# Hybrid attention and RG-LRU layer on eight cores: affine steps of the layer norm behind the next tile's first sums, last tile centred into another buffer and stored in quarters

## Chip, cores and metric

One Trainium2 chip, eight cores that all run the same program, each on its own prompt stream and on two of the sixteen sample streams. The metric is the device time in microseconds (us) of the slowest core. Before the change it is 947.53 us (median of 3 runs, 946.94 to 947.53).

## What is computed

```python
def _layer_norm(y, g, b):
    mu = jnp.mean(yf, axis=-1, keepdims=True)
    var = jnp.mean(jnp.square(yf - mu), axis=-1, keepdims=True)
    return ((yf - mu) * lax.rsqrt(var + LN_EPS) * g + b)

z = x @ W_in + b_in        # split: q | k | v | attn gate | lru input | lru gate
o_attn = sliding-window attention with sinks and ALiBi, in chunks of 64
h      = RG-LRU over a width-4 causal convolution
u = concat([o_attn * silu(g_attn), h * silu(g_lru)], axis=-1)
y = _layer_norm(DEEPNORM_ALPHA * x + u @ W_out, ln_g, ln_b)
```

A core has 2048 prompt rows and 2 x 32 sample rows of width 2048 (D). Beside y it returns key and value windows, convolution tails and LRU states.

## The kernel before, in words

The program is written by engine: one function for each queue, with semaphores between them, and every engine works through its list in order. There are two passes (p = 0 and 1) of 1024 prompt rows; pass 1 also has the 64 sample rows. In a pass the input projection comes first, in blocks of 128 columns (order: x0 K0 g0 q0 q1 x1 ...). A block of pass 1 is three groups of 512, 256 and 320 rows, with 16 matmuls each (`ip_half`, L523), in three PSUM banks used in turn; ScalarE moves a group out (`group`), and only then can a group three places later use its bank. Attention and LRU steps are laid between the blocks by a table that the change does not touch.

Then comes the output projection with the layer norm, over tiles of 128 rows: NTILE is 8 in pass 0 and 9 in pass 1, whose last tile has the 64 sample rows. A tile t has four column groups cg of 512, of 16 matmuls each (`y_part`, L689), and uses PSUM banks 0 to 3 (t even) or 4 to 7 (t odd), so tile t+2 waits until ScalarE has read the banks' tile t (`ysq_a`, L899). Tile t lives in buffer `yy[:, t % 4, :]`, where SyncE has loaded the rows of x (`xr_load`). VectorE does for each tile, in its `for t` loop:

- four sums (L1173): alpha * x + PSUM into yy, with the row sum into `lnst`
- two small operations (L1178, L1181) that make minus the mean
- `tail(t - 1)`: centre (L1156), (y - mean) * gamma over 2048 columns in place, and shift (L1161), y * scale + beta in place
- the reciprocal (L1186) of the root that ScalarE made for tile t: ScalarE squares the centred y over 2048 columns (L899), then takes the root (L902)

After the loop comes `tail` of the last tile, whose shift is in two halves (`store_parts`). SyncE stores a tile when its shift is done (L1302), waits for the store to land, and loads the rows of tile t+4 into the same buffer. At the end of pass 0 the buffers yy, gamma and beta share their place with what pass 1 needs, so three things wait for all stores of pass 0: ScalarE before it moves the third group of K0 (L775), GpSimd before it loads the gate weights and then the weights of block q1 (L1213, L1196), and SyncE before it loads biases. ScalarE's first work of pass 1, moving x0 out (L791), stands behind its root of tile 7.

Of the kernel before, what the change touches and what calls it, by code (L numbers as in the profile page):

```python
# [10 lines left out]
ALU = mybir.AluOpType  # L11
# [3 lines left out]
D = 2048  # L15
# [14 lines left out]
NTILE = [8, 9]  # L30
# [253 lines left out]
def build():  # L284
# [16 lines left out]
    yp = dout("yp", [SEQ, D]); ys = dout("ys", [2 * NS, D])  # L301
# [51 lines left out]
    lnst = sb("lnst", [128, 4, 8], F32)  # L353
# [40 lines left out]
    lng = sb("lng", [128, D], F32)  # L394
    lnb = sb("lnb", [128, D], F32)
    yy = sb("yy", [128, 4, D], F32)
# [20 lines left out]
    y_out = [Sig(nc, "y%d_stored" % i) for i in range(4)]  # L417
# [45 lines left out]
    yrt_a = Sig(nc, "y_root")  # L463
    rs_d = Sig(nc, "y_scale")
    tail_d = Sig(nc, "y_affine")
# [287 lines left out]
    def prog_act(e):  # L753
        def group(p, blk, gi):
# [4 lines left out]
            if blk == "q0" and gi == 0 and p == 1:  # L759
                for s, n in zip(y_out, STORES):  # L760
                    e.wait_ge(s.sem, 16 * n)
# [7 lines left out]
            if blk[0] == "K":  # L769
                j = num(blk)  # L770
                if p == 1 and gi == 2 and j == 0:
                    for s, n in zip(y_out, STORES):
                        e.wait_ge(s.sem, 16 * n)
# [132 lines left out]
    def prog_dve(e):  # L906
# [189 lines left out]
        n = sk_d.on(e.tensor_scalar(out=sk8[:], in0=nsk, scalar1=8.0, scalar2=None, op0=ALU.mult))  # L1096
# [5 lines left out]
        n = lam_d.on(e.tensor_scalar(out=lam[:, 2, :], in0=lam0, scalar1=-1.0, scalar2=None, op0=ALU.mult))  # L1102
# [5 lines left out]
        n = lam_d.on(e.tensor_tensor(out=lam[:, 1, :], in0=lam[:, 1, :], in1=lam[:, 2, :], op=ALU.add))  # L1108
        e.wait_ge(lam_d.sem, n)
        n = lam_d.on(e.tensor_scalar(out=lamc[:], in0=lam[:, 1, :], scalar1=-4.0, scalar2=None, op0=ALU.mult))  # L1110
        e.wait_ge(lam_d.sem, n)

        for p in range(2):
            nun = len(UNITS[p])
            for st in STEPS[p]:
                kind = st[0]
                if kind == "pad":
                    if (p, st[1]) != (1, 0):
                        pad(p, st[1])
                elif kind == "ev" and st[1][0] in "ga":  # L1120
                    gate(p, st[1], st[2])
                elif kind == "v":
                    if st[1] == 0 and p == 0:
                        e.wait_ge(ev_a.sem, 2 * KOUT)
                        pt_set.on(e.memset(PS[:, 3:8, :].rearrange("p a b -> p (a b)"), 0.0))
                    if st[1] == 0 and p == 1:
                        e.wait_ge(ysq_a.sem, 8)
                        pt_set.on(e.memset(PS[:, 5, :], 0.0))
                    v_move(p, st[1])
                elif kind == "ck":  # L1130
                    ck_move()
                elif kind == "kout":
                    kout()
                elif kind == "L":
                    lru(p, st[1], st[2])
                elif kind == "S":
                    biased(p, st[1])
                elif kind == "V":
                    normed(p, st[1])
                elif kind == "O" and PL.oev[(p, st[1])][0] == "d":  # L1140
                    o_gated(p, st[1])
            if p == 0:
                e.wait_ge(pv_mm.sem, PL.un_end[0])
                e.wait_ge(st_mm.sem, PL.un_end[0])
                e.tensor_copy(out=KT[:, :, 0:128], in_=KT[:, :, NPP:NPP + 128])
                hist_d.on(e.tensor_copy(out=V[:, 0, :, :], in_=V[:, 8, :, :]))
            else:
                e.wait_ge(ost_tr.sem, 1)
                e.tensor_copy(out=ost[:, 0:512], in_=PS[0:12, 6, :])
                ost_d.on(e.tensor_copy(out=ost[:, 512:1024], in_=PS[0:12, 7, :]))  # L1150

            def tail(t):
                nr, yb, k = rows_of(p, t), t % 4, 8 * p + t
                if t == 0:
                    e.wait_ge(ln_in.sem, 32 * (p + 1))
                n = tail_d.on(e.scalar_tensor_tensor(out=yy[0:nr, yb, :], in0=yy[0:nr, yb, :], scalar=lnst[0:nr, yb, 5:6],  # L1156
                                                     in1=lng[0:nr, :], op0=ALU.add, op1=ALU.mult))
                e.wait_ge(tail_d.sem, n)
                e.wait_ge(rs_d.sem, k + 1)
                for lo, hi in store_parts(p, t):  # L1160
                    tail_d.on(e.scalar_tensor_tensor(out=yy[0:nr, yb, lo:hi], in0=yy[0:nr, yb, lo:hi],  # L1161
                                                     scalar=lnst[0:nr, yb, 7:8], in1=lnb[0:nr, lo:hi], op0=ALU.mult,
                                                     op1=ALU.add))

            for t in range(NTILE[p]):
                nr, yb, k = rows_of(p, t), t % 4, 8 * p + t
                e.wait_ge(xr_in[yb].sem, 16 * (2 * p + t // 4 + 1))
                if k >= 4:
                    e.wait_ge(tail_d.sem, TAILS[k - 4])
                for cg in range(4):  # L1170
                    e.wait_ge(y_mm.sem, PL.ym[(p, t, cg)])
                    part = yy[0:nr, yb, cg * 512:(cg + 1) * 512]
                    n = yev_d.on(e.scalar_tensor_tensor(out=part, in0=part, scalar=ALPHA, in1=PS[0:nr, (t % 2) * 4 + cg, :],  # L1173
                                                        op0=ALU.mult, op1=ALU.add, accum_out=lnst[0:nr, yb, cg:cg + 1]))
                if p == 0 and t == 7:
                    pad(1, 0)
                e.wait_ge(yev_d.sem, n)
                n = mu_d.on(e.tensor_reduce(out=lnst[0:nr, yb, 4:5], in_=lnst[0:nr, yb, 0:4], axis=AX.X, op=ALU.add,  # L1178
                                            negate=True))
                e.wait_ge(mu_d.sem, n)  # L1180
                n = mu_d.on(e.tensor_scalar(out=lnst[0:nr, yb, 5:6], in0=lnst[0:nr, yb, 4:5], scalar1=1.0 / D, scalar2=None,  # L1181
                                            op0=ALU.mult))
                if t >= 1:
                    tail(t - 1)
                e.wait_ge(yrt_a.sem, k + 1)
                n = rs_d.on(e.reciprocal(out=lnst[0:nr, yb, 7:8], in_=lnst[0:nr, yb, 7:8]))  # L1186
            e.wait_ge(mu_d.sem, 2 * (8 * p + NTILE[p]))
            tail(NTILE[p] - 1)


    def prog_pool(e):
# [13 lines left out]
        for p in range(2):  # L1205
# [3 lines left out]
            else:  # L1209
                wload(1, 3)  # L1210
                for s, n in zip(y_out, STORES):
                    e.wait_ge(s.sem, 16 * n)
# [38 lines left out]
    def prog_sp(e):  # L1251
        c_const.on(e.dma_start(out=cst[:], in_=cst_d), 16)

        def rows(p, t, d_p, d_s):
            return d_p[p * NPP + t * 128:p * NPP + (t + 1) * 128, :] if t < 8 else d_s

        for p in range(2):
            if p == 1:
                for s, n in zip(y_out, STORES):
                    e.wait_ge(s.sem, 16 * n)  # L1260
# [37 lines left out]
            for t in range(NTILE[p]):  # L1298
                parts = store_parts(p, t)
                for q, (lo, hi) in enumerate(parts):  # L1300
                    e.wait_ge(tail_d.sem, TAILS[8 * p + t] - len(parts) + q + 1)
                    y_out[t % 4].on(e.dma_start(out=rows(p, t, yp, ys)[:, lo:hi], in_=yy[0:rows_of(p, t), t % 4, lo:hi]),  # L1302
                                    16)
                if p == 1 and t == 0:
                    e.wait_ge(ost_d.sem, 1)
                    st_out.on(e.dma_start(out=hp, in_=ost[0:1, :]), 16)
                    st_out.on(e.dma_start(out=cvp, in_=ost[1:4, :]), 16)
                    for s in range(2):
                        st_out.on(e.dma_start(out=hs[s:s + 1, :], in_=ost[4 + 4 * s:5 + 4 * s, :]), 16)
                        st_out.on(e.dma_start(out=cvs[s], in_=ost[5 + 4 * s:8 + 4 * s, :]), 16)  # L1310
                if t + 4 < NTILE[p]:
                    e.wait_ge(y_out[t % 4].sem, 16 * (p * STORES[t % 4] + t // 4 + 1))
                    xr_load(t + 4)
# [1 line left out]
        e.wait_ge(win_out.sem, 16 * 4)  # L1315
        e.wait_ge(k_out.sem, 16 * 3)
        e.wait_ge(v_out.sem, 16 * 3)
        e.wait_ge(y_out[0].sem, 16 * (STORES[0] + 4))
        for s, n in zip(y_out[1:], STORES[1:]):
            e.wait_ge(s.sem, 16 * (n + 2))  # L1320

    prog_pe(nc.tensor)
    prog_act(nc.scalar)
# [5 lines left out]

def store_parts(p, t):  # L1330

    return [(0, D // 2), (D // 2, D)] if t == NTILE[p] - 1 else [(0, D)]

TAILS = list(itertools.accumulate(1 + len(store_parts(p, t)) for p in range(2) for t in range(NTILE[p])))

STORES = [sum(len(store_parts(0, t)) for t in range(8) if t % 4 == b) for b in range(4)]


def rows_of(p, t):
    return 128 if t < 8 else 2 * NS
# [115 lines left out]
```

## Time and profile before

| | |
|---|---|
| median of 3 runs | 947.53 us |
| the profiled execution | 948.46 us |
| its span, first to last instruction, slowest core (core 7) | 947.4 us |
| spans of the eight cores | 940.5 to 947.4 us |
| PE busy | 888.9 us (94%) |
| DVE (VectorE) busy | 574.0 us (61%) |
| ACT (ScalarE) busy | 522.9 us (55%) |
| mean granted TensorE clock, core 7 | 0.986 |

The trace is of core 7 unless a row says otherwise; times in it count from the span's start. A timeline row gives start, duration, engine, line of the kernel, operation, output and inputs, how many instructions are merged, and in brackets how long the engine sat idle before and who released it. The profiled execution lies 1.1 us above its own span and 0.9 us above the median.

### The profile page before, as it was taken

What the parts mean: (1) busy time and instruction counts of PE and PEld (TensorE: products, weight loads), DVE (VectorE), ACT (ScalarE), POOL (GpSimd) and SP (SyncE); (2) the same over time, 40 slices, a digit from 0 to 9 for tenths busy, and PEclk for the clock granted to TensorE, in tenths of its full rate; (3) what the DMA queues carried; (4) which work ended last, traced back from release to release, by engine and by line L of the source; (5) the groups of instructions that cost most, each with busy time, mean ns of one, the idle gap of its engine ahead of it and who ended that gap; (6) DMA issues with size and microseconds to landing.
All of it is one profiled execution on the core that took longest, in us unless ns stands there. A gap on an engine that the chain in (4) does not pass through costs nothing.

```text
span 947.4 us, 17336 instructions; the slowest of 8 cores (940.5 to 947.4 us)
## 1 busy us (share of the span) xinstructions
PE 888.9 (94%) x5928; PEld 480.6 (51%) x5928; DVE 574.0 (61%) x1082; ACT 522.9 (55%) x886; POOL 71.4 (8%) x137
## 2 busy tenths in 40 slices
PE   4789999999999989999989999999999997999993
PEld 1235655444554534444556866666666655444441
DVE  1025578777788722746715486777879786055655
ACT  0055579987978902212273479698897986031221
POOL 9000010000000040000020000000000000000000
PEclk9999999999999989999999999999999999999997
DMA  9998066634344299996596224232223223964423
GB/s 123 162 185 146 11 102 99 103 45 74 62 57 61 39 178 238 231 227 177 184 160 98 42 35 74 46 68 46 48 44 68 46 45 68 200 238 164 162 84 111
DMA packets 27069, 103.06 MB, mean 109 GB/s; under 512 B 4188, under 2 KB 7388, under 8 KB 20648
## 3 DMA queue, kind: packets, MB, share of 16 engines
q0 software_dynamic: 19920, 60.33, 41.6%
q1 hardware_dynamic: 7064, 41.62, 12.6%
q8 instruction: 50, 0.82, 0.3%
q14 instruction: 35, 0.29, 0.1%
HBM read 144.53 MB, written 18.14 MB: 172 GB/s over the span
## 4 chain that ended last, share of the span: by engine, by line
PE 76%; DVE 7%; DMA 6%; issue 5%; ACT 4%; POOL 2%; DVEq 0%; ACTq 0%; POOLq 0%; SPq 0%
PE p_PS L523 38%; PE p_PS L689 25%; DMA s_wb<-win 5%; PE p_PS L642 3%; PE p_PS L536 3%; PE p_PS L668 2%; PE p_PS L617 2%; PE p_PS L580 1%; ACT s_P L857 1%; DMA yp<-s_yy 1%; DVE s_yy L1156 1%; PE p_PS L681 1%; POOL s_w L1203 1%; POOL s_xT L1200 1%; DVE s_gA L921 1%
## 5 line engine op out<-in xcount | busy, mean ns | idle before, releaser
L523 PE MATMUL p_PS<-s_xT,s_wb 128*128 128x512 bf16 (+2 forms) x2528 | 465.5, 340 | 7.2 <-DMA s_wb<-win 3.4
L523 PEld LDWEIGHTS p_PS<-s_xT,s_wb 128*128 128x128 bf16 x2528 | 239.7, 98 | 198.0 <-issue 13.4
L899 ACT ACTIVATE p_PS<-s_yy,s_lnst 128x2048 f32<-128x2048 f32 (+1 forms) x17 | 33.5, 1972 | 216.0 <-DVE s_lnst L1181 216.0
L689 PE MATMUL p_PS<-s_woB,s_uT 128*128 128x512 bf16 (+1 forms) x544 | 130.4, 388 | 4.3 <-ACT p_PS L899 4.3
L689 PE MATMUL p_PS<-s_woA,s_uT 128*128 128x512 bf16 (+1 forms) x544 | 126.2, 379 | 0.0
L1173 DVE SCALAR_TENSOR_TENSOR s_yy<-s_yy,p_PS 128x512 f32<-128x512 f32 (+1 forms) x68 | 44.9, 683 | 115.2 <-PE p_PS L689 100.2
L857 ACT ACTIVATE s_P<-s_ssc,s_negm 128x193 bf16<-128x193 f32 (+3 forms) x272 | 100.3, 449 | 9.2 <-DVE s_osb L1056 8.8
L689 PEld LDWEIGHTS p_PS<-s_woB,s_uT 128*128 128x128 bf16 (+1 forms) x544 | 54.4, 100 | 71.8 <-issue 11.3
L689 PEld LDWEIGHTS p_PS<-s_woA,s_uT 128*128 128x128 bf16 (+1 forms) x544 | 53.6, 99 | 63.8
L1196 POOL DMA_DIRECT2D s_wb<-win x62 | 33.0, 542 | 654.7 <-PE p_PS L523 643.3
L913 DVE SCALAR_TENSOR_TENSOR s_gbuf<-s_tA,s_gbuf 128x512 f32<-128x512 f32 (+2 forms) x40 | 23.8, 598 | 91.7 <-ACT s_gbuf L800 91.3
L868 ACT COPY s_PTs<-p_PS 128x1024 bf16<-128x1024 bf16 x68 | 68.7, 1011 | 9.2 <-PE p_PS L642 8.8
L1034 DVE TENSOR_TENSOR s_ssc<-p_PS,s_bias 128x768 f32<-128x768 f32 (+2 forms) x68 | 62.5, 919 | 10.0 <-PE p_PS L617 9.9
L1039 DVE TENSOR_REDUCE s_nmx<-s_ssc 128x4 f32<-128x768 f32 (+2 forms) x68 | 62.7, 922 | 7.7 <-DVE s_ssc L1034 0.9
L966 DVE SCALAR_TENSOR_TENSOR s_xc<-s_xl,s_cst,s_xc 128x1024 f32<-128x1024 f32 (+1 forms) x48 | 63.3, 1318 | 3.4
L798 ACT ACTIVATE s_tA<-p_PS,s_bth 128x512 f32<-128x512 f32 (+2 forms) x80 | 48.7, 608 | 25.7 <-PE p_PS L523 22.1
L642 PE MATMUL p_PS<-s_identb,s_P 128*128 128x128 bf16 (+1 forms) x528 | 48.3, 222 | 0.8 <-ACT s_P L857 0.7
L506 PE MATMUL p_PS<-s_xT,s_w 128*128 128x512 bf16 x128 | 31.8, 393 | 18.1 <-DMA s_xT<-xt 18.0
L791 ACT ACTIVATE s_xl<-p_PS,s_cst 128x512 f32<-128x512 f32 (+1 forms) x32 | 19.7, 625 | 50.8 <-PE p_PS L506 40.9
L642 PEld LDWEIGHTS p_PS<-s_identb,s_P 128*128 128x128 bf16 (+1 forms) x528 | 34.2, 103 | 16.4 <-issue 2.5
L1161 DVE SCALAR_TENSOR_TENSOR s_yy<-s_yy,s_lnst,s_lnb 128x2048 f32<-128x2048 f32 (+2 forms) x19 | 40.2, 2125 | 3.1 <-DVE s_yy L1156 3.1
L1156 DVE SCALAR_TENSOR_TENSOR s_yy<-s_yy,s_lnst,s_lng 128x2048 f32<-128x2048 f32 (+1 forms) x17 | 39.8, 2341 | 3.6 <-DMA s_lnb<-lnb 3.6
(133 smaller groups left out, 861.1 us busy)
## 6 DMA issues: line engine op xcount, KB each, us to landing
s_wb<-win POOLq DMA_DIRECT2D x62, 512.0 KB, 6.3
s_yy<-xp SPq DMA_DIRECT2D x16, 1024.0 KB, 11.2
yp<-s_yy SPq DMA_DIRECT2D x15, 1024.0 KB, 4.8
s_woA<-wouta POOLq DMA_DIRECT2D x8, 1024.0 KB, 16.0
s_xT<-xt POOLq DMA_DIRECT2D x16, 272.0 KB, 69.5
s_xT<-xt POOLq DMA_DIRECT2D x16, 256.0 KB, 18.7
s_woB<-woutb POOLq DMA_DIRECT2D x4, 1024.0 KB, 14.2
s_w<-w POOLq DMA_DIRECT2D x16, 128.0 KB, 16.7
```

What stands on the lines that cost most here:

```text
L523: ins = e.matmul(PS[:, b, 0:hi - lo], lhsT=wpart(p, i, k), rhs=xT[:, k, lo:hi], start=(k == 0), stop=(k == 15))
L642: ins = e.transpose(pt[r0:r1, col + w * 128:col + (w + 1) * 128], P[:, u % 2, w, k0:k0 + r1 - r0], identb[:])
L689: ins = e.matmul(PS[0:nr, b, :], lhsT=uT[:, k, t * 128:t * 128 + nr], rhs=rhs, start=(k == 8), stop=(k == 7))
L798: t_a.on(e.activation(out=tA[s % 2][:, 0:hi - lo], in_=src, func=AF.Tanh, bias=bih, scale=0.5))
L857: ins = e.activation(out=P[:, u % 2, w, ko_:ko_ + nk + 1], in_=ssc[:, u % 2, w, ko_:ko_ + nk + 1], func=AF.Exp, scale=0.125, bias=negm[:, ...
L868: pc_a.on(e.copy(out=PTs[:, u % 2, :], in_=PS[:, 5, :].bitcast(BF16)))
L966: lr_d.on(e.scalar_tensor_tensor(out=xc[:, 0:w], in0=xl[:, i:i + w], scalar=cw[:, c, i:i + 1], in1=xc[:, 0:w], op0=ALU.mult, op1=ALU.add))
L1034: k = tt_d.on(e.tensor_tensor(out=here.rearrange("p (h a) k -> p h a k", h=2), in0=PS[:, 3:5, 0:384].rearrange("p h (a k) -> p h a k", a=2 ...
L1039: k = tt_d.on(e.tensor_reduce(out=nmx[:, u % 2, :], in_=here, axis=AX.X, op=ALU.max, negate=True))
L1156: n = tail_d.on(e.scalar_tensor_tensor(out=yy[0:nr, yb, :], in0=yy[0:nr, yb, :], scalar=lnst[0:nr, yb, 5:6], in1=lng[0:nr, :], op0=ALU.add ...
L1161: tail_d.on(e.scalar_tensor_tensor(out=yy[0:nr, yb, lo:hi], in0=yy[0:nr, yb, lo:hi], scalar=lnst[0:nr, yb, 7:8], in1=lnb[0:nr, lo:hi], op0 ...
L1173: n = yev_d.on(e.scalar_tensor_tensor(out=part, in0=part, scalar=ALPHA, in1=PS[0:nr, (t % 2) * 4 + cg, :], op0=ALU.mult, op1=ALU.add, accu ...
```

## The change

The function `tail` becomes three: `scale` (the reciprocal), `centre` and `shift`. For tiles 1 and up they run for tile t-1 behind the first sum (cg 0) of tile t; for tile 0 they run behind the mean of tile 1. The last tile of a pass is centred into the next buffer, `y_from`, (t + 1) % 4, which may be written while ScalarE still reads the tile's own; its scale comes behind its centre, and its shift and store are in four parts of 512 columns.

```diff
+            def scale(t):
+                nr, yb, k = rows_of(p, t), t % 4, 8 * p + t
+                e.wait_ge(yrt_a.sem, k + 1)
+                rs_d.on(e.reciprocal(out=lnst[0:nr, yb, 7:8], in_=lnst[0:nr, yb, 7:8]))
+
+            def centre(t):
                 nr, yb, k = rows_of(p, t), t % 4, 8 * p + t
                 if t == 0:
                     e.wait_ge(ln_in.sem, 32 * (p + 1))
-                n = tail_d.on(e.scalar_tensor_tensor(out=yy[0:nr, yb, :], in0=yy[0:nr, yb, :], scalar=lnst[0:nr, yb, 5:6],
-                                                     in1=lng[0:nr, :], op0=ALU.add, op1=ALU.mult))
-                e.wait_ge(tail_d.sem, n)
+                if y_from(p, t) != yb:
+                    e.wait_ge(y_out[y_from(p, t)].sem, 16 * (p * STORES[y_from(p, t)] + 2))
+                tail_d.on(e.scalar_tensor_tensor(out=yy[0:nr, y_from(p, t), :], in0=yy[0:nr, yb, :],
+                                                 scalar=lnst[0:nr, yb, 5:6], in1=lng[0:nr, :], op0=ALU.add, op1=ALU.mult))
+
+            def shift(t):
+                nr, yb, k = rows_of(p, t), t % 4, 8 * p + t
+                yf = y_from(p, t)
+                e.wait_ge(tail_d.sem, TAILS[k] - len(store_parts(p, t)))
                 e.wait_ge(rs_d.sem, k + 1)
                 for lo, hi in store_parts(p, t):
...
@@ in the loop over cg
+                    if t > 1 and cg == 0:
+                        scale(t - 1)
+                        centre(t - 1)
+                        shift(t - 1)
...
-                if t >= 1:
-                    tail(t - 1)
-                e.wait_ge(yrt_a.sem, k + 1)
-                n = rs_d.on(e.reciprocal(out=lnst[0:nr, yb, 7:8], in_=lnst[0:nr, yb, 7:8]))
+                if t == 1:
+                    scale(0)
+                    centre(0)
+                    shift(0)
+            t = NTILE[p] - 1
             e.wait_ge(mu_d.sem, 2 * (8 * p + NTILE[p]))
-            tail(NTILE[p] - 1)
+            centre(t)
+            scale(t)
+            shift(t)
...
 def store_parts(p, t):
 
-    return [(0, D // 2), (D // 2, D)] if t == NTILE[p] - 1 else [(0, D)]
+    return [(q * D // 4, (q + 1) * D // 4) for q in range(4)] if t == NTILE[p] - 1 else [(0, D)]
+
+
+def y_from(p, t):
+
+    return (t + (t == NTILE[p] - 1)) % 4
```

The store takes its rows from `y_from` as well, and the waits for all stores at the end count the new number of them.

On VectorE, the end of pass 1, from the last full tile to the last instruction of the program; before (L1173 is a sum, L1156 a centre, L1161 a shift, L1186 a reciprocal):

```order
L1173 SCALAR_TENSOR_TENSOR s_yy,s_lnst<-s_yy,p_PS 64x512 x4
L1178 TENSOR_REDUCE s_lnst<-s_lnst 64x1
L1181 TENSOR_SCALAR s_lnst<-s_lnst 64x1
L1156 SCALAR_TENSOR_TENSOR s_yy<-s_yy,s_lnst,s_lng 128x2048
L1161 SCALAR_TENSOR_TENSOR s_yy<-s_yy,s_lnst,s_lnb 128x2048
L1186 RECIPROCAL s_lnst<-s_lnst 64x1
L1156 SCALAR_TENSOR_TENSOR s_yy<-s_yy,s_lnst,s_lng 64x2048
L1161 SCALAR_TENSOR_TENSOR s_yy<-s_yy,s_lnst,s_lnb 64x1024 x2
```

and now (L1184 is a sum, L1163 a centre, L1172 a shift, L1155 a reciprocal):

```order
L1184 SCALAR_TENSOR_TENSOR s_yy,s_lnst<-s_yy,p_PS 64x512
L1155 RECIPROCAL s_lnst<-s_lnst 128x1
L1163 SCALAR_TENSOR_TENSOR s_yy<-s_yy,s_lnst,s_lng 128x2048
L1172 SCALAR_TENSOR_TENSOR s_yy<-s_yy,s_lnst,s_lnb 128x2048
L1184 SCALAR_TENSOR_TENSOR s_yy,s_lnst<-s_yy,p_PS 64x512 x3
L1193 TENSOR_REDUCE s_lnst<-s_lnst 64x1
L1196 TENSOR_SCALAR s_lnst<-s_lnst 64x1
L1163 SCALAR_TENSOR_TENSOR s_yy<-s_yy,s_lnst,s_lng 64x2048
L1155 RECIPROCAL s_lnst<-s_lnst 64x1
L1172 SCALAR_TENSOR_TENSOR s_yy<-s_yy,s_lnst,s_lnb 64x512 x4
```

The centre and shift of tile 7 have moved from behind the last tile's mean to behind its first sum; behind the mean there is now the last tile's own centre at once, then its reciprocal, then four shifts.

On VectorE at the end of pass 0, with what each waits for (y_root is ScalarE's root, xr3_loaded the rows of tile 7, y0_stored the store from buffer 0):

```order
L1184 SCALAR_TENSOR_TENSOR s_yy,s_lnst<-s_yy,p_PS 128x512 [waits xr3_loaded,y_affine,outproj_group]
L1155 RECIPROCAL s_lnst<-s_lnst 128x1 [waits y_root]
L1163 SCALAR_TENSOR_TENSOR s_yy<-s_yy,s_lnst,s_lng 128x2048
L1172 SCALAR_TENSOR_TENSOR s_yy<-s_yy,s_lnst,s_lnb 128x2048 [waits y_affine,y_scale]
L1184 SCALAR_TENSOR_TENSOR s_yy,s_lnst<-s_yy,p_PS 128x512 [waits outproj_group] x3
L957 COPY s_xl<-s_convst 128x3 [waits lru_dve,outproj_group]
...
L1163 SCALAR_TENSOR_TENSOR s_yy<-s_yy,s_lnst,s_lng 128x2048 [waits y_mean,y0_stored]
L1155 RECIPROCAL s_lnst<-s_lnst 128x1 [waits y_root]
L1172 SCALAR_TENSOR_TENSOR s_yy<-s_yy,s_lnst,s_lnb 128x512 [waits y_affine,y_scale]
```

The affine steps of tile 6 now stand behind the wait for the rows of tile 7 and ahead of three of its four sums.

## Rows read from the trace of the kernel before

**Rows 1.** The page: shares of the chain that ended last, by engine

```profile
PE 76%; DVE 7%; DMA 6%; issue 5%; ACT 4%; POOL 2%; DVEq 0%; ACTq 0%; POOLq 0%; SPq 0%
```

**Rows 2.** The chain in order of time: start us, us, what

```profile
464.76 9.11 DMA yp<-s_yy
474.92 13.07 DMA s_wb<-win
...
836.11 96.98 PE p_PS L689 x448
```

**Rows 3.** Timeline of DVE at the end of pass 1

```profile
926.28 0.68 DVE L1173 SCALAR_TENSOR_TENSOR s_yy<-s_yy,p_PS 64x512 f32<-64x512 f32 x1 [0.36 <-PE p_PS L689]
...
933.18 0.68 DVE L1173 SCALAR_TENSOR_TENSOR s_yy<-s_yy,p_PS 64x512 f32<-64x512 f32 x1 [2.77 <-PE p_PS L689]
...
934.23 0.15 DVE L1181 TENSOR_SCALAR s_lnst<-s_lnst 64x1 f32<-64x1 f32 x1
...
939.16 2.32 DVE L1156 SCALAR_TENSOR_TENSOR s_yy<-s_yy,s_lnst,s_lng 64x2048 f32<-64x2048 f32 x1
941.66 2.47 DVE L1161 SCALAR_TENSOR_TENSOR s_yy<-s_yy,s_lnst,s_lnb 64x1024 f32<-64x1024 f32 x2 [0.17 <-DVE s_yy L1156]
```

**Rows 4.** Timeline of ACT there: the roots of tiles 7 and 8

```profile
922.80 0.30 ACT L902 ACTIVATE s_lnst<-s_lnst,s_epsb 128x1 f32<-128x1 f32 x1
...
936.71 0.30 ACT L902 ACTIVATE s_lnst<-s_lnst,s_epsb 64x1 f32<-64x1 f32 x1
```

**Rows 5.** SP's timeline; stores: count, KB each, median us to landing; a stretch

```profile
943.01 1.67 SPq L1302 DMA_DIRECT2D ys<-s_yy  x2
...
ys<-s_yy SPq DMA_DIRECT2D x2, 256.0 KB, 3.0
...
vwp<-s_vst SPq DMA_DIRECT2D x1, 128.0 KB, 1.7
...
945.00:946.00 1.00, 0.00 (x0) 0.00 (x0) 0.00 (x0) 0.00 (x0) 0.00 (x0) 0.50 0.94 209
```

**Rows 6.** Timeline of PE over the first blocks of pass 1

```profile
453.43 20.11 PE L523 MATMUL p_PS<-s_xT,s_wb 128*128 128x512 bf16 x128
475.08 2.33 PE L523 MATMUL p_PS<-s_xT,s_wb 128*128 128x320 bf16 x16 [1.54 <-ACT s_KTs L777]
478.65 5.36 PE L523 MATMUL p_PS<-s_xT,s_wb 128*128 128x512 bf16 x32 [1.24 <-ACT s_gbuf L800]
...
484.73 2.33 PE L523 MATMUL p_PS<-s_xT,s_wb 128*128 128x320 bf16 x16 [0.28 <-ACT s_QT L783]
...
488.26 1.89 PE L523 MATMUL p_PS<-s_xT,s_wb 128*128 128x512 bf16 x8 [0.76 <-DMA s_wb<-win]
```

**Rows 7.** Timeline of ACT there: first group of x0, third group of K0

```profile
457.46 0.67 ACT L791 ACTIVATE s_xl<-p_PS,s_cst 128x512 f32<-128x512 f32 x1
...
473.95 0.42 ACT L775 ACTIVATE s_kf<-p_PS,s_cst 128x192 f32<-128x192 f32 x1 [7.21 <-DMA yp<-s_yy]
```

**Rows 8.** Timeline of DVE in pass 0: tiles 2 and 7, and the last tail

```profile
385.33 0.69 DVE L1173 SCALAR_TENSOR_TENSOR s_yy<-s_yy,p_PS 128x512 f32<-128x512 f32 x1 [1.41 <-DMA s_yy<-xp]
...
450.28 0.69 DVE L1173 SCALAR_TENSOR_TENSOR s_yy<-s_yy,p_PS 128x512 f32<-128x512 f32 x1 [3.89 <-PE p_PS L689]
...
453.70 0.69 DVE L1173 SCALAR_TENSOR_TENSOR s_yy<-s_yy,p_PS 128x512 f32<-128x512 f32 x1 [1.51 <-PE p_PS L689]
...
459.70 2.33 DVE L1156 SCALAR_TENSOR_TENSOR s_yy<-s_yy,s_lnst,s_lng 128x2048 f32<-128x2048 f32 x1
```

**Rows 9.** Timeline of DVE on core 0, tile 7 of pass 0, second sum

```profile
444.71 0.69 DVE L1173 SCALAR_TENSOR_TENSOR s_yy<-s_yy,p_PS 128x512 f32<-128x512 f32 x1 [0.24 <-PE p_PS L689]
```

**Rows 10.** Timeline of POOL, weights of q1; DMA by stretch (last: share, GB/s)

```profile
474.92 0.54 POOL L1196 DMA_DIRECT2D s_wb<-win  x1
...
467.00:470.00 3.00, 3.00 (x19) 1.72 (x18) 2.77 (x3) 0.00 (x0) 0.00 (x0) 1.00 0.96 213
```

**Rows 11.** Timeline of SP in pass 0: load of tile 7's rows

```profile
440.80 0.33 SPq L1282 DMA_DIRECT2D s_yy<-xp  x1
```

More of the change, by code:

```diff
@@ L1150, in prog_dve @@
                 ost_d.on(e.tensor_copy(out=ost[:, 512:1024], in_=PS[0:12, 7, :]))
-            def tail(t):
+            def scale(t):
[3 more added lines that the diff above has]
+            def centre(t):
                 nr, yb, k = rows_of(p, t), t % 4, 8 * p + t
@@ L1155, in tail @@
                     e.wait_ge(ln_in.sem, 32 * (p + 1))
-                n = tail_d.on(e.scalar_tensor_tensor(out=yy[0:nr, yb, :], in0=yy[0:nr, yb, :], scalar=lnst[0:nr, yb, 5:6],
-                                                     in1=lng[0:nr, :], op0=ALU.add, op1=ALU.mult))
-                e.wait_ge(tail_d.sem, n)
+                if y_from(p, t) != yb:
[6 more added lines that the diff above has]
+                e.wait_ge(tail_d.sem, TAILS[k] - len(store_parts(p, t)))
                 e.wait_ge(rs_d.sem, k + 1)
                 for lo, hi in store_parts(p, t):
-                    tail_d.on(e.scalar_tensor_tensor(out=yy[0:nr, yb, lo:hi], in0=yy[0:nr, yb, lo:hi],
+                    tail_d.on(e.scalar_tensor_tensor(out=yy[0:nr, yf, lo:hi], in0=yy[0:nr, yf, lo:hi],
                                                      scalar=lnst[0:nr, yb, 7:8], in1=lnb[0:nr, lo:hi], op0=ALU.mult,
@@ L1301, in prog_sp @@
                     e.wait_ge(tail_d.sem, TAILS[8 * p + t] - len(parts) + q + 1)
-                    y_out[t % 4].on(e.dma_start(out=rows(p, t, yp, ys)[:, lo:hi], in_=yy[0:rows_of(p, t), t % 4, lo:hi]),
-                                    16)
+                    y_out[t % 4].on(e.dma_start(out=rows(p, t, yp, ys)[:, lo:hi],
+                                                in_=yy[0:rows_of(p, t), y_from(p, t), lo:hi]), 16)
                 if p == 1 and t == 0:
@@ L1317, in prog_sp @@
         e.wait_ge(v_out.sem, 16 * 3)
-        e.wait_ge(y_out[0].sem, 16 * (STORES[0] + 4))
-        for s, n in zip(y_out[1:], STORES[1:]):
-            e.wait_ge(s.sem, 16 * (n + 2))
+        for s, n in zip(y_out, ALLSTORES):
+            e.wait_ge(s.sem, 16 * n)
     prog_pe(nc.tensor)
@@ L1330, in store_parts @@
 def store_parts(p, t):
-    return [(0, D // 2), (D // 2, D)] if t == NTILE[p] - 1 else [(0, D)]
+    return [(q * D // 4, (q + 1) * D // 4) for q in range(4)] if t == NTILE[p] - 1 else [(0, D)]
+def y_from(p, t):
+    return (t + (t == NTILE[p] - 1)) % 4
 TAILS = list(itertools.accumulate(1 + len(store_parts(p, t)) for p in range(2) for t in range(NTILE[p])))
 STORES = [sum(len(store_parts(0, t)) for t in range(8) if t % 4 == b) for b in range(4)]
+ALLSTORES = [STORES[b] + sum(len(store_parts(1, t)) for t in range(9) if t % 4 == b) for b in range(4)]
 def rows_of(p, t):
```

## Prediction
> **What bounds the kernel now.** I read the page's chain first: three quarters of it is TensorE, and DVE, DMA and "issue" share most of the rest [rows 1]. So an edit on VectorE can pay only where TensorE is not the last to be waited for. The chain in order of time shows two such places [rows 2]: at the end of pass 0 it leaves TensorE for a store of y (9.11 us) and a load of weights (13.07 us), and in pass 1 one unbroken piece of 448 matmuls (96.98 us, 13.85 us for the 64 of a full tile) ends at 933.1, after which nothing but VectorE and the last store is left. Between these places the affine steps lie beside matmuls and moving them is worth nothing.
>
> **Part 1, the end of the program.** Column groups are 3.45 us apart: sums that wait for PE start at 926.28 and 933.18, two groups apart [rows 3]. So the last tile's first group is ready at 922.8, and the root of tile 7 ends at 923.1 [rows 4]. Behind that first sum the change puts the reciprocal, centre and shift of tile 7, which now stand between 934.23 and 939.16 and take 4.9 us [rows 3]. They run from 923.4 to 928.4. The second sum, ready at 926.28, starts 2.1 us late, the third (929.73) and fourth (933.18) on time. So the move is free, covered by 10.35 us between first and fourth group, and the mean ends at 934.4 as before. Its cover would be gone if 0.7 + 4.9 us exceeded that, which is far off.
>
> Then the last tile's centre starts at 934.5 instead of 939.16 and ends at 936.85. It may, since it writes another buffer than the one that ScalarE reads; the wait for that buffer's older store is for tile 5, long landed. The scale is next late: the root ends at 937.01 [rows 4]. With 0.1 us to the reciprocal, 0.15 us for it and 0.15 us for the wait behind it, the first shift starts at 937.4, where it was 941.66: **4.25 us** earlier. Two halves take 2.47 us [rows 3]. Four quarters cost two more starts, somewhere from 0.02 us each (sums of 512 columns last 0.68 us [rows 3] and follow each other at 0.61 us) to 0.12 us (half against whole). I take 2.6 us, so the last shift ends at 940.0 instead of 944.1: 4.1 us.
>
> The last store is then 128 KB instead of 256 KB. The halves landed 3.0 us after their issue, while data moved at 209 GB/s, so 1.25 us of that is data [rows 5]; a quarter has half of it, which gives 2.4 us. Bounds: 1.7 us, what a 128 KB store from all partitions took [rows 5], and 3.0 us, the half. The issues on SP, 1.67 us for two with the wait between them [rows 5], do not hold up quarters 0.65 us apart. So the landing gives 0.6 us more (0 to 1.3). **Sum at the end: 4.7 us.**
>
> A page of the Trainium skill speaks against this edit: "DMA: Bandwidth & Descriptors", sections "Anatomy of one DMA" and "Bandwidth", fits about 2.0 us plus bytes over 436 GB/s per DMA and tells to batch to 1 MiB. By that fit a quarter is 2.3 us and a half 2.6 us, an estimate which makes the landing term 0.3 instead of 0.6 us if the DMAs overlap. The rows show two stores in flight together; the series case is a rival below.
>
> **Part 2, from pass 0 to pass 1.** Here TensorE idles 1.54, 1.24, 0.28 and 0.76 us, 3.8 us in all [rows 6]. The first comes from ScalarE, which sat 7.21 us until the last store of pass 0 had landed before it moved K0's third group [rows 7]; the second is what piled up behind it; the 0.76 is the weights of q1, which GpSimd could issue only at 474.92, for the same store [rows 10]. The 0.28 is ScalarE keeping pace on q0, and where weights are in time some 0.34 of that kind replaces the 0.76. So 3.2 us can go, if the store lands earlier.
>
> On a core whose rows of tile 7 come in time (core 0: the second sum waits for PE, at 444.71 [rows 9]) the mean stays where it is, the tail of tile 6 is stored before the last tile instead of with it, and the last shift starts some 4 us earlier. The store then has all it needs.
>
> Core 7, the slowest, is worse off. Its rows of tile 7, issued at 440.80 [rows 11], come at 450.2 [rows 8], so all three moved operations of tile 6 are now in front of three late sums: first sum 450.28, moved steps 450.9 to 455.75, fourth sum at 456.95 instead of 453.70 [rows 8]: 3.25 us late. What is queued behind this: the mean, ScalarE's square and root, and behind these ScalarE's first move of x0, at 460.7 instead of 457.46 [rows 7]. TensorE needs that bank after x0's three groups, 7.35 us (3.45 + 1.75 + 2.15) after 453.43 [rows 6], at 460.8, and gets it at 461.5. That is a **new wait of 0.7 us**. The first shift of tile 7 starts at 461.3, where the last centre started at 459.70 and its shift at 462.2: 0.9 us earlier only. The queues are then full of 1 MB of stores and the weights of q0 either way (DMA share 0.96 [rows 10]), so the last store lands 1.4 us earlier at the least, 4 us at the most since the store of tile 6 is out of the way. With 1.4 us, 1.3 us of PE's idle time is recovered net; with 3 us or more, 3.2 - 0.7 = 2.5 us. I take the middle: **1.9 us**. SP's loads up to tile 7 keep their times, as each waits for the landing of a store issued behind the same transfers.
>
> Other moves cost nothing. The tightest is tile 2 in pass 0: sum at 385.33 [rows 8], 0.6 + 4.9 + 1.9 us to its last sums, 0.5 us mean, 2.1 us square, so the banks are free at 395.4. Tile 4 wants them at 453.43 - 4 x 13.85 = 398.0: 2.6 us to spare.
>
> **Sum.** 4.7 + 1.9 = 6.6 us. The profiled execution (948.46 us) would become 941.9, its span of 947.4 would be 940.8. The median shown is 0.9 us lower than that execution, so the forecast is 947.53 - 6.6 = **940.9 us**.
>
> **Rivals.**
> - Only the end pays. What the boundary gives is taken back in pass 1 by attention and LRU waits, or eaten by the late sums of core 7. 947.5 - 4.7 = 942.8 us. For it: the slowest core is the one with the late rows. Against: everything in pass 1 follows its own start. Chance 0.15.
> - Quarters of 64 rows take as long to move as halves. Data would start at 939.1 and take 4 x 1.25 us, to 944.1, where it ended at 946.6: 2.5 us, in all 4.4 us, 943.1 us. Against: the 128 KB store landed in 1.7 us [rows 5]. Chance 0.12.
> - The quarters run in series, each after the landing of the last: 4 x 2.4 us from 938.1, to 947.7 against 947.2 before. 1.4 us stay, 946.1 us. By the fit of the Trainium skill's page named above it would be 4 x 2.3 us, an estimate. Against: the two halves, issued 1.2 us apart, both took 3.0 us. Chance 0.02.
> - Slower: the wait for the rows of tile 7 now holds up tile 6's affine steps, and through the square it holds ScalarE's move of x0. Past 449.5, each us of lateness is a us of TensorE. Landing at 457.4 eats all of 4.7 + 3.2; at 460 the stall is 10.6 us and the time 950.2 us. For it: the store of tile 5 now starts 2 us earlier, beside that load. Against: the load would need 19 us instead of 9. Chance 0.05, a fifth of it within 0.2%.
> - The forecast has the remaining 0.66.
>
> **Numbers.** Low end: quarters at 2.5 us and a landing of 1.7 us (5.5 us), and 3.2 us at the boundary: 938.8. High end: slow quarters (2.5 us) with 1.3 us: 943.7. That leaves out less than 2 in 10. Within 0.2% (1.9 us, about what a measurement can tell here): the series case and a fifth of the slow one, 0.03. Slower 0.04, faster 0.93.
>
> **What would show it.** Right: last centre of pass 1 at the mean, last shift ending some 3 us after the root; PE's wait for K0's third group gone; on a core with late rows a new wait of PE for ScalarE's move of x0, under 1 us. Wrong: quarters landing over 3 us after issue; ScalarE still waiting several us at the K0 group; a stall of PE in the output projection of pass 0.

## The result and the profile after

The changed kernel takes 0.9921 of the time before (95% interval 0.9903 to 0.9938), which is 7.5 us less (5.9 to 9.2), about 940.0 us against the 940.9 forecast. A second set of runs gave 0.9925 (0.9912 to 0.9938), 941.5 against 948.7 us. In some executions of most versions some cores run at a lower granted clock (0.96 or less where the others have 0.99) and 20 us or more longer (this is why the plain median of the six runs of the change is 952.2 us), so ratios are of executions without such cores, and in a profile that has them only the other cores are read. In the first profile of the change these are:

```profile
core 4: 936.8 us, clock 0.990
core 5: 935.9 us, clock 0.988
```

The end of pass 1 on core 5, timeline of DVE, then of ACT and SP, then the store's count, size and landing. These answer to [rows 3 to 5]:

```profile
916.03 0.68 DVE L1184 SCALAR_TENSOR_TENSOR s_yy<-s_yy,p_PS 64x512 f32<-64x512 f32 x1 [2.36 <-PE p_PS L689]
...
916.72 2.32 DVE L1163 SCALAR_TENSOR_TENSOR s_yy<-s_yy,s_lnst,s_lng 128x2048 f32<-128x2048 f32 x1
...
921.49 0.67 DVE L1184 SCALAR_TENSOR_TENSOR s_yy<-s_yy,p_PS 64x512 f32<-64x512 f32 x1
...
922.94 0.68 DVE L1184 SCALAR_TENSOR_TENSOR s_yy<-s_yy,p_PS 64x512 f32<-64x512 f32 x1 [0.77 <-PE p_PS L689]
...
927.44 0.15 DVE L1196 TENSOR_SCALAR s_lnst<-s_lnst 64x1 f32<-64x1 f32 x1
927.76 2.34 DVE L1163 SCALAR_TENSOR_TENSOR s_yy<-s_yy,s_lnst,s_lng 64x2048 f32<-64x2048 f32 x1 [0.18 <-DVE s_lnst L1196]
930.32 0.15 DVE L1155 RECIPROCAL s_lnst<-s_lnst 64x1 f32<-64x1 f32 x1 [0.21 <-ACT s_lnst L902]
930.59 2.73 DVE L1172 SCALAR_TENSOR_TENSOR s_yy<-s_yy,s_lnst,s_lnb 64x512 f32<-64x512 f32 x4
```

```profile
929.92 0.30 ACT L902 ACTIVATE s_lnst<-s_lnst,s_epsb 64x1 f32<-64x1 f32 x1
```

```profile
931.41 2.45 SPq L1320 DMA_DIRECT2D ys<-s_yy  x4
...
ys<-s_yy SPq DMA_DIRECT2D x4, 128.0 KB, 2.3
```

The affine steps of the last full tile run between the first and second sum (916.7 to 921.5). The second sum is late, the third already waits for PE again. Behind the mean (927.44) comes the last tile's centre at once, then a wait of 0.21 us for the root, then the four shifts. From the mean's last operation to the end of the last shift it was 9.9 us and is 5.9 us.

The start of pass 1 on core 5, timeline of PE and of ACT, against [rows 6, 7]:

```profile
450.40 27.48 PE L523 MATMUL p_PS<-s_xT,s_wb 128*128 128x512 bf16 x176
...
478.60 2.33 PE L523 MATMUL p_PS<-s_xT,s_wb 128*128 128x320 bf16 x16 [0.29 <-ACT s_QT L783]
...
481.71 1.89 PE L523 MATMUL p_PS<-s_xT,s_wb 128*128 128x512 bf16 x8 [0.34 <-ACT s_QT L783]
```

```profile
465.63 0.42 ACT L775 ACTIVATE s_kf<-p_PS,s_cst 128x192 f32<-128x192 f32 x1 [1.92 <-PE p_PS L523]
```

TensorE has one piece of 176 matmuls where it had 128, a gap of 1.54 us, 16, a gap of 1.24 us, and 32. ScalarE's move of K0's third group now waits for PE, not for the store.

For all cores at once I divide the span in four at marks that stand in both orders (the first matmul of x0 and of q1, the last operation of the last tile's mean), and take medians over the eight cores, before and in the second set's profile of the change (span 939.3 us):

| piece | before, us | change, us |
|---|---|---|
| to the start of x0 of pass 1 | 451.3 | 451.9 |
| x0 to the first matmul of q1 | 33.5 | 31.3 |
| q1 to the last tile's mean (L1181 before, L1196 now) | 446.1 | 445.8 |
| the mean to the end of the span | 13.17 | 8.42 |

The gain is where the forecast has it: 4.75 us at the end, 2.2 us at the boundary, and pass 1 takes nothing back. The 2.2 us is a median over cores, and the program ends with its slowest core. Before, x0 to q1 took 32.7 to 34.8 us, longest on core 7, the slowest; now it takes 31.3 us on seven cores and 33.1 us on core 0. The latest start of q1 on any core moved from 488.26 to 485.20 us, 3.1 us. The start of x0, 0.6 us later by the median, is spread over 3 to 4 us in both profiles; with pass 0 in the old order (the kernel with pass 1 alone, below) its median is 452.6 us, so this is not a cost of the order.

### The profile page after: what moved, and what is told of

It reads as the page before. It is cut to its first block, busy times and chain, and to the rows that moved or that the text cites. A ratio compares the mean times of both kernels' runs of the same rounds, so it can differ in the third digit from the quotient of the medians.

```text
span 962.6 us, 17350 instructions; the slowest of 8 cores (935.9 to 962.6 us)
## 1 busy us (share of the span) xinstructions
PE 914.0 (95%) x5928; PEld 486.7 (51%) x5928; DVE 575.2 (60%) x1086; ACT 522.6 (54%) x886; POOL 71.4 (7%) x137
## 4 chain that ended last, share of the span: by engine, by line
PE 81%; DVE 5%; ACT 4%; issue 4%; DMA 3%; POOL 2%; DVEq 0%; ACTq 0%; POOLq 0%
PE p_PS L523 41%; PE p_PS L689 27%; PE p_PS L642 3%; DMA s_xT<-xt 3%; PE p_PS L536 3%; PE p_PS L668 2%; PE p_PS L617 2%; PE p_PS L580 1%; ACT s_P L857 1%; PE p_PS L681 1%; POOL s_w L1221 1%; POOL s_xT L1218 1%; DVE s_gA L921 1%; ACT p_PS L899 1%; DVE s_mm L999 1%
## 5 line engine op out<-in xcount | busy, mean ns | idle before, releaser
L899 ACT ACTIVATE p_PS<-s_yy,s_lnst 128x2048 f32<-128x2048 f32 (+1 forms) x17 | 33.5, 1970 | 242.9 <-DVE s_lnst L1196 242.9
L689 PE MATMUL p_PS<-s_woB,s_uT 128*128 128x512 bf16 (+1 forms) x544 | 143.2, 416 | 3.9 <-ACT p_PS L899 3.9
L689 PE MATMUL p_PS<-s_woA,s_uT 128*128 128x512 bf16 (+1 forms) x544 | 141.0, 412 | 0.0
L1184 DVE SCALAR_TENSOR_TENSOR s_yy<-s_yy,p_PS 128x512 f32<-128x512 f32 (+1 forms) x68 | 45.3, 684 | 133.9 <-PE p_PS L689 114.5
L689 PEld LDWEIGHTS p_PS<-s_woB,s_uT 128*128 128x128 bf16 (+1 forms) x544 | 57.2, 106 | 80.7 <-issue 45.4
L689 PEld LDWEIGHTS p_PS<-s_woA,s_uT 128*128 128x128 bf16 (+1 forms) x544 | 57.2, 105 | 75.0 <-issue 40.4
L1163 DVE SCALAR_TENSOR_TENSOR s_yy<-s_yy,s_lnst,s_lng 128x2048 f32<-128x2048 f32 (+1 forms) x17 | 39.7, 2337 | 6.1 <-DMA s_lnb<-lnb 5.7
L1172 DVE SCALAR_TENSOR_TENSOR s_yy<-s_yy,s_lnst,s_lnb 128x2048 f32<-128x2048 f32 (+2 forms) x23 | 40.7, 1792 | 3.0 <-DVE s_yy L1163 2.7
```

Source lines behind the costliest of these rows:

```text
L689: ins = e.matmul(PS[0:nr, b, :], lhsT=uT[:, k, t * 128:t * 128 + nr], rhs=rhs, start=(k == 8), stop=(k == 7))
L899: ysq_a.on(e.activation(out=PS[0:nr, b:b + 4, :].rearrange("p a b -> p (a b)"), in_=yy[0:nr, yb, :], func=AF.Square, bias=lnst[0:nr, yb, 5 ...
L1172: tail_d.on(e.scalar_tensor_tensor(out=yy[0:nr, yf, lo:hi], in0=yy[0:nr, yf, lo:hi], scalar=lnst[0:nr, yb, 7:8], in1=lnb[0:nr, lo:hi], op0 ...
```

## The experiments

### One pass at a time

The change again as it is, then with the new order, second buffer and quarters in one pass only (`P` is that pass; the other keeps the old order, the old buffer and halves; the edits that bring the old order back are left out here).

```diff
-                    if t > 1 and cg == 0:
+                    if p == P and t > 1 and cg == 0:
...
-    return (t + (t == NTILE[p] - 1)) % 4
+    return (t + (p == P and t == NTILE[p] - 1)) % 4
```

> The changed kernel again, beside the two that have only one pass of it. My theory (4.7 us at the end of the program, 1.9 us or more where pass 0 meets pass 1): 6 to 8 us under the kernel before, ratio 0.992 to 0.994. Rival, only the end pays: 0.995. On a die at full clock TensorE idles under 1 us between the start of x0 and the weights of q1.

> Only pass 1 has the new order, the second buffer and the quarters; pass 0 is as before. Theory: the end term alone, 4.5 to 4.9 us faster (ratio 0.995), last landing 2.3 to 2.4 us after its issue, and TensorE still idles 2 to 4 us at the start of pass 1. Rival, the store in quarters gives nothing: 3.5 to 4 us. Rival, the gain comes from pass 0: under 2 us.

> Only pass 0 has the new order, the second buffer and the quarters; pass 1 is as before. Theory: TensorE's idle time for the third group of K0 and for g0 is gone, 1.7 to 3.2 us faster (ratio 0.9966 to 0.998). Rival, what the boundary gives is taken back in pass 1: within 0.5 us of before, with the idle time gone all the same.

Measured, all beside the same runs of before (948.71 us): both passes 0.9925, 941.5 us, with TensorE idle 0.6 us between x0 and q1 on seven cores as expected, but 2.5 us on core 0 (read below); pass 1 alone 0.9948 (0.9934 to 0.9962), 943.6 us, 4.9 us faster by the ratio; pass 0 alone 0.9966 (0.9953 to 0.9979), 945.7 us, 3.2 us faster. The two sum to 8.1 us where both together gave 7.1, so they add up within the intervals. With pass 1 alone, core 0, timelines of PE and of ACT:

```profile
474.87 2.33 PE L523 MATMUL p_PS<-s_xT,s_wb 128*128 128x320 bf16 x16 [0.99 <-ACT s_KTs L777]
478.44 5.36 PE L523 MATMUL p_PS<-s_xT,s_wb 128*128 128x512 bf16 x31 [1.24 <-ACT s_gbuf L800]
```

```profile
473.74 0.42 ACT L775 ACTIVATE s_kf<-p_PS,s_cst 128x192 f32<-128x192 f32 x1 [6.66 <-DMA yp<-s_yy]
```

and with pass 0 alone, core 7:

```profile
451.36 27.48 PE L523 MATMUL p_PS<-s_xT,s_wb 128*128 128x512 bf16 x176
479.56 2.33 PE L523 MATMUL p_PS<-s_xT,s_wb 128*128 128x320 bf16 x16 [0.29 <-ACT s_QT L783]
```

Each half removes its own wait and leaves the other. The rival that only the end pays falls: pass 0 pays 3.2 us (2.0 to 4.5) by itself.

### Halves instead of quarters

```diff
-    return [(q * D // 4, (q + 1) * D // 4) for q in range(4)] if t == NTILE[p] - 1 else [(0, D)]
+    return [(0, D // 2), (D // 2, D)] if t == NTILE[p] - 1 else [(0, D)]
```

> The changed kernel, but the last shift and store of each pass in halves as before. The shift is then 0.26 us shorter (2.47 against 2.73 us), the last store lands 3.0 instead of 2.3 us after its issue. Theory: 0.3 to 0.5 us slower than with quarters. Rival, quarters cost as much as they give: no difference. Either is close to what the timing can tell, so the landing and the last shift in the profile decide.

Measured 0.9929 (0.9915 to 0.9943), 941.5 us: the timing cannot tell it from quarters. The profile can. The last shift and the store, DVE's timeline on core 0 and its DMA rows:

```profile
932.41 2.47 DVE L1172 SCALAR_TENSOR_TENSOR s_yy<-s_yy,s_lnst,s_lnb 64x1024 f32<-64x1024 f32 x2
...
ys<-s_yy SPq DMA_DIRECT2D x2, 256.0 KB, 3.0
```

From the mean to the end of the span it is 8.88 to 8.93 us on cores 0 to 3, with quarters 8.42 to 8.55 us: quarters are worth 0.3 to 0.5 us, 0.26 us more of shift for 0.7 us less of landing.

### The last tile centred in place

```diff
-    return (t + (t == NTILE[p] - 1)) % 4
+    return t % 4
...
-                if y_from(p, t) != yb:
-                    e.wait_ge(y_out[y_from(p, t)].sem, 16 * (p * STORES[y_from(p, t)] + 2))
+                if t == NTILE[p] - 1:
+                    e.wait_ge(ysq_a.sem, k + 1)
```

> The changed kernel, but the last tile of a pass is centred in place, so its centre waits for ScalarE's square of the same buffer. Theory: the second buffer is what lets the centre run beside the square. Without it the centre starts about 2.0 us later, at the end of the square, and ends about 1.9 us behind the root, so the end of the program comes 1.8 to 2.1 us later than in the changed kernel; 2 us of the 4.7 are the buffer's, the rest is the order's. Rival, the order alone gives all: no difference to the changed kernel.

Measured 0.9957 (0.9945 to 0.9969), 944.4 us against 948.7, so 2.9 us more than with the second buffer. Core 0, all engines at the end:

```profile
932.40 0.15 DVE L1196 TENSOR_SCALAR s_lnst<-s_lnst 64x1 f32<-64x1 f32 x1
932.70 1.97 ACT L899 ACTIVATE p_PS<-s_yy,s_lnst 64x2048 f32<-64x2048 f32 x1 [11.42 <-DVE s_lnst L1196]
...
934.91 2.34 DVE L1163 SCALAR_TENSOR_TENSOR s_yy<-s_yy,s_lnst,s_lng 64x2048 f32<-64x2048 f32 x1 [2.35 <-ACT p_PS L899]
937.17 0.15 DVE L1155 RECIPROCAL s_lnst<-s_lnst 64x1 f32<-64x1 f32 x1
937.44 2.73 DVE L1172 SCALAR_TENSOR_TENSOR s_yy<-s_yy,s_lnst,s_lnb 64x512 f32<-64x512 f32 x4
```

VectorE waits 2.35 us for the square, and the first shift comes 5.04 us behind the mean instead of 3.15: 1.9 us, as expected. From the mean to the end of the span it is 10.28 us by the median of the cores, where it was 8.42. The remaining 1.0 us the expectation had left out, and its cause is not shown. The same delay stands at the end of pass 0, and there x0 to q1 takes 32.2 to 33.4 us on four of the eight cores, where 31.3 is the undisturbed length. But one of these, core 5, is a core with late rows, single cores of this length stand in other profiles with the second buffer too (33.1 us in the change, 33.3 us with only the last move), and 1.0 us is within the intervals. Of the 4.75 us at the end, 1.9 are the buffer's and 0.45 the quarters'; what is left, some 2.4, I put down to the order.

### Only the tile before the last moved

```diff
-                    if t > 1 and cg == 0:
+                    if t == NTILE[p] - 1 and cg == 0:
```

(the earlier tiles keep centre and shift of the tile before and then their own reciprocal behind the mean; that part of the edit is left out here)

> The changed kernel, but only the affine steps of the tile before the last are moved behind the first sum; those of the earlier tiles stand where they stood before. Theory: moving the earlier ones is worth nothing, so the time is that of the changed kernel within 0.5 us (6 to 8 us under before). Rival, the earlier stores matter for the loads and the DMA queues: 1 us or more slower than the changed kernel.

Measured 0.9929 (0.9916 to 0.9943), 941.1 us: no difference to the change. That the other eleven moves (six tiles of pass 0 and seven of pass 1 are moved in the change, one of each here) cost and bring nothing holds within some 2 us, what the two intervals leave.

### Late rows: the rival on the slow side

SyncE issues the load of tile 7's rows of pass 0 only behind the landing of a later store; nothing is left out. In the first kernel that is the store of tile 4. In the next three it is that of tile 5, and they have three orders: the change, the kernel before, and a version of the change whose affine steps of tile t-1 stand, in pass 0, ahead of the wait for the rows of tile t. The edit shown is that of tile 5.

```diff
-                    xr_load(t + 4)
+                    if (p, t) != (0, 3):
+                        xr_load(t + 4)
+                if p == 0 and t == 5:
+                    e.wait_ge(y_out[1].sem, 16 * 2)
+                    xr_load(7)
```

> The changed kernel, but in pass 0 SyncE issues the load of tile 7's rows only after the store of tile 4 has landed, so that the rows come late, at a time L. Theory: TensorE then waits for the bank of x0's first group, since ScalarE's move of it stands behind the square and root of tile 7: a stall of about L + 11.3 us - (start of x0 + 7.4 us). With L 5 to 8 us later than before, that is 5 to 8 us, and the kernel is no faster than before or slower. Rival, DVE has room enough: no stall of TensorE at K0, time as the changed kernel.

> The changed kernel with the load of tile 7's rows issued only after the store of tile 5 has landed, some 10 us later than before. This is the rival on the slow side, made on purpose. Theory: with L the first sum of tile 7, TensorE's stall for the bank of x0 is L + 11.3 - (start of x0 + 7.4) us. With L some 6 us later than in the changed kernel's late cores (455 to 457) that is 7 to 9 us, and K0's third group waits for the store again: the time is 947 to 951 us, so all the gain is gone. Rival: the waits overlap others that are there anyway, 944 us or less.

> The same late load in the kernel before, where nothing but the four sums and the mean stand between the rows and ScalarE's square. Theory: the stall is about 4.9 us shorter for the same L, 2 to 4 us, and the kernel is 1 to 4 us slower than before. Rival: the late rows cost the same in both orders.

> The same late load in the version whose affine steps of tile 6 stand ahead of the wait for tile 7's rows (pass 0 only). Theory: the stall is that of the old order, 2 to 4 us, and the time 4 to 5 us under that of the changed kernel with late rows. Rival: no difference between the two.

First the length of the chain from the first sum of tile 7 to ScalarE's move of x0. The change with the load behind tile 5's store, core 5 (DVE, ACT, PE):

```profile
450.13 0.69 DVE L1184 SCALAR_TENSOR_TENSOR s_yy<-s_yy,p_PS 128x512 f32<-128x512 f32 x1 [7.43 <-DMA s_yy<-xp]
...
460.58 1.03 ACT L791 ACTIVATE s_xl<-p_PS,s_cst 128x512 f32<-128x512 f32 x2
...
461.39 14.91 PE L523 MATMUL p_PS<-s_xT,s_wb 128*128 128x512 bf16 x96 [2.66 <-ACT s_xl L791]
```

the order before, core 0:

```profile
453.30 0.69 DVE L1173 SCALAR_TENSOR_TENSOR s_yy<-s_yy,p_PS 128x512 f32<-128x512 f32 x1 [11.13 <-DMA s_yy<-xp]
...
458.88 1.03 ACT L791 ACTIVATE s_xl<-p_PS,s_cst 128x512 f32<-128x512 f32 x2
...
459.91 14.69 PE L523 MATMUL p_PS<-s_xT,s_wb 128*128 128x512 bf16 x94 [2.74 <-ACT s_xl L791]
```

the steps ahead, core 1:

```profile
450.19 0.69 DVE L1188 SCALAR_TENSOR_TENSOR s_yy<-s_yy,p_PS 128x512 f32<-128x512 f32 x1 [3.57 <-DMA s_yy<-xp]
...
455.77 0.67 ACT L791 ACTIVATE s_xl<-p_PS,s_cst 128x512 f32<-128x512 f32 x1
...
451.26 27.48 PE L523 MATMUL p_PS<-s_xT,s_wb 128*128 128x512 bf16 x176
```

It is 10.45 us in the change and 5.58 us in the other two: the 4.9 us of the three moved operations, to 0.05 us. With nearly the same rows (450.13, 450.19) and starts of x0 (451.20, 451.26) one core stalls 2.66 us and the other not at all. The formula of the expectation gives 2.8 us for the first and 2.1 us for core 7 of the kernel with the load behind tile 4, which measured 1.87. Over all sixteen cores of the two late kernels in the new order it is at most 0.2 us off on the seven that stall (0.79 to 2.66 us), and at or below zero on the nine that do not.

The times: behind tile 4's store 0.9937 (0.9924 to 0.9951), 942.7 us, 1.6 us above the kernel with only the last move, timed beside it, though the two intervals overlap; behind tile 5's store 0.9967 (0.9952 to 0.9983), 3.1 us faster than before instead of 7. So the rival's place and its price for each us are shown. Its size is not. Behind tile 4's store I expected a stall of 5 to 8 us, and the longest was 1.87. Behind tile 5's I expected rows at 455 to 457 and a time of 947 to 951 us, but the store of tile 5 itself lands earlier in the new order: SyncE issued the load behind it at 439.4 to 444.9 us, in the old order at 447.9 to 450.9, and the first sums came at 445 to 450 us (old order: 453 to 457). The late load never reached the point where the whole gain is gone, and I did not find out what happens there.

The order before with late rows has no ratio that can be used: the 1.0287 measured is of executions that all had cores at a clock of 0.954 to 0.960. The four cores of its profile at 0.985 to 0.989 end at 943.6 to 946.7 us, inside the spans of before, with stalls of 2.3 to 2.8 us; x0 to q1 takes 34.8 to 36.0 us on them, where before it was 32.7 to 34.8. The version ahead with late rows has no interval either, from two executions: they took 939.0 and 939.9 us, the three of the change with the same late load 941.8 to 945.1. Its profile ends at 938.8 us with no wait for x0's bank on any core (I expected 2 to 4 us, but its first sums came at 445 to 450 us too), that of the change with late rows at 940.8.

### The steps ahead of the wait, without late rows

```diff
+                if p == 0 and t > 1:
+                    scale(t - 1)
+                    centre(t - 1)
+                    shift(t - 1)
                 e.wait_ge(xr_in[yb].sem, 16 * (2 * p + t // 4 + 1))
...
-                    if t > 1 and cg == 0:
+                    if p == 1 and t > 1 and cg == 0:
```

> The changed kernel, but in pass 0 the affine steps of tile t-1 stand ahead of the wait for the rows of tile t, not behind its first sum; pass 1 is unchanged. Theory: where the rows of tile 7 come late, the mean of tile 7 is then no longer late with them by 4.9 us, the wait for x0's bank goes, and the time is that of the changed kernel or up to 1 us less; where rows are in time, no difference. Rival: waiting for the root of tile t-1 ahead of the first sum delays the sums, 0.5 us or more slower.

> The version with the steps ahead in pass 0, once more and with its own interval: ratio to before 0.990 to 0.993. If it is a real gain over the changed kernel (0.9921 and 0.9925), the ratio stays at 0.992 or below and no core shows a wait for x0's bank or for K0's third group; if it was chance, it is 0.9925 or above.

Measured 0.9913 (0.9900 to 0.9926), 940.0 us against 948.7; and again 0.9925 (0.9905 to 0.9945), from two executions. x0 to q1 is 31.3 us on all eight cores of the first profile, without a wait for x0's bank or for the store. So it removes the wait that it is meant to remove. Whether it is faster than the change (0.9921, 0.9925) these intervals do not settle; the second run went against it.

## Why the prediction was right, and what it missed

**The end of the program (4.7 us forecast).** Measured 4.75 us from the pieces of the span, 4.9 us from pass 1 alone. The mean still comes 1 us behind the last sum's start, the reciprocal starts 0.1 us behind the root as worked out, the first shift starts 3.15 us behind the mean (3.17 forecast). Two small terms were off, and they cancel: four shifts last 2.73 us (2.6 taken), and the last store lands in 2.3 us (2.4 taken). The 2.73 us is the row of halves carried on: each further start costs about 0.12 us, the upper end of what I had. The section "Anatomy of one DMA" of the Trainium skill's page "DMA: Bandwidth & Descriptors" gives its fit, 2.0 us plus bytes over 436 GB/s, for DMAs that GpSimd issues; these stores are SyncE's, of 64 partitions. Carried over to them it is, as an estimate, 2.3 us for a quarter, which agrees, and 2.6 us for a half, which took 3.0; so it undervalued the quarters (0.3 us of landing where the rows had 0.6 and the runs 0.7). That the quarters run in series, or move at the time of halves, is out: four issued within 2.45 us land 2.3 us after their issue each.

**The boundary (1.9 us forecast).** Pass 0 alone gave 3.2 us (2.0 to 4.5), the pieces 2.2 us by the median and 3.1 us by the latest start of q1. The mechanism held: the store no longer holds K0's third group on any core of the two profiles of the change, and on all but one of these sixteen cores the idle time left is the 0.28 and 0.34 us named. The term that was mis-sized is the 1.3 us taken off 3.2 for the late rows of core 7, the middle of its own bounds (1.3 and 2.5 us recovered); the runs lean to 3.2 us with no deduction, but the interval begins at 2.0, close to the forecast. That core 7 had late rows was read rightly: its row at 450.28 names PE, but its first group of sums was ready at some 443.1 us (453.43 less three groups of 3.45), and the load issued at 440.80 landed 9.2 us later. But I treated the lateness as that core's own. It is not that core's own: in the second profile core 7 has its first sum at 442.28 and TensorE does not wait for x0's bank there. Core 0 pays instead (VectorE, ScalarE, TensorE):

```profile
448.44 0.69 DVE L1184 SCALAR_TENSOR_TENSOR s_yy<-s_yy,p_PS 128x512 f32<-128x512 f32 x1 [1.13 <-PE p_PS L689]
...
450.04 0.16 DVE L1155 RECIPROCAL s_lnst<-s_lnst 128x1 f32<-128x1 f32 x1 [0.90 <-ACT s_lnst L902]
...
454.91 0.68 DVE L1184 SCALAR_TENSOR_TENSOR s_yy<-s_yy,p_PS 128x512 f32<-128x512 f32 x1
...
459.87 1.03 ACT L791 ACTIVATE s_xl<-p_PS,s_cst 128x512 f32<-128x512 f32 x2
...
460.90 19.89 PE L523 MATMUL p_PS<-s_xT,s_wb 128*128 128x512 bf16 x125 [1.84 <-ACT s_xl L791]
```

This is the new wait of the forecast, ScalarE's move of x0 held by late sums of tile 7, on one core of eight and with 1.84 instead of 0.7 us. The formula for late rows gives 0.8 us here; most of the rest is in the row at 450.04, a link that the prediction had not: the reciprocal behind the first sum waits 0.90 us for the root of tile 6, because tile 6's own sums were pushed back in the same way. I had taken that root as always in time. Core 7 has the same wait, 0.64 us, and it costs TensorE nothing there. That core 0 pays 1.84 us and the span is still 939.3 us is luck in part: its x0 started 2.4 us earlier than on the core where x0 came last.

**What lies between.** Forecast free, and so it is within what was measured: q1 to the mean is 0.3 us shorter, not longer, and moving only the last tile's neighbour gives the same time. In the output projection of pass 0 TensorE waits once in either order, 1.93 us for ScalarE's square (at 368 us on core 0), and not again until x0. The rival that pass 1 takes the gain back is out.

**The slower rival.** Its place and price (one us of TensorE for each us of rows past a point that lies 4.9 us sooner than in the old order) are measured above; its condition did not arise, and could not be forced by the loads tried.

## What to carry to other kernels

Look where the chain leaves the busiest engine: here two places, 4.7 and some 2 to 3 us, hold all that was measured of moving thirteen tiles' affine steps, and the moves elsewhere brought nothing within some 2 us. Work moved behind the first step of the next item inherits that step's wait for its input; ahead of the wait it does not, and the length of the chain from that input to the next engine's work is the number to compare. If one engine reads a buffer while the next step rewrites it in place, a second buffer is worth the reader's whole pass where nothing else is left to do (here 1.9 us, for a square of 1.97 us).

## What was not expected of the hardware

In an order that starts the stores earlier, the load behind one of them came earlier as well: the same edit of the load put the first sum of tile 7 at 445 to 450 us in the new order and at 453 to 457 in the old. And which core has its rows late changes between executions of the same pass 0, on the same chip: core 0 had its first sum of tile 7 at 448.44 in the change and at 440.12 in the kernel with pass 0 alone. So a wait read on the slowest core of one profile is not that core's property.
